# Filler products moved and added around the first phases of a pooled mixture-of-experts layer

## The edit

Five of the 24 fillers at the head go away, and six stand between the halo products and the first pooling products. Ahead of the ranks there are ten fillers in place of six, ahead of the one-hot gather fourteen in place of eight. Eight new fillers of 320 columns stand behind the last gate and up unit of round 0, ahead of the product that lists the slots of expert 0 and of the transposes of the gates; they read `value`, so they stand behind a wait for its parts, and write columns of `ps_y` that nobody reads.

```diff
-WARM = 24
+WARM = 19
+WARM_POOL = 6
+WARM_SECOND = 8
 WARM_ROUTE = 5
 WARM_NORM = 6
-WARM_CHOSEN = 6
-WARM_PLACE = 8
+WARM_CHOSEN = 10
+WARM_PLACE = 14
...
             hots = hot[:].rearrange("p t n -> p (t n)")
+            values = value[:].rearrange("p t e c q -> p (t e c q)")[:, 0:NT * S]
...
+            warm(WARM_POOL, ps_gu[:, 3, :], gu_bias[:])
             pool_rows(0)
             pool_rows(1)
             mix_rows(0)
...
                     if k == KD - 1 and first:
+                        pe.wait_ge(gate_parts, 2 * PARTS - 1)
+                        warm(WARM_SECOND, ps_y[:, 1, BANK - NT * S:], values)
                         pe.wait_ge(hot_step, 4)
                         list_slots(listed_0).then_inc(hot_used, 1)
```

## What the kernel has to compute

```python
def _pool_mixer(x, w, scale):
    ...
    for g, win in enumerate(POOL_WINDOWS):
        c = slice(g * POOL_GROUP, (g + 1) * POOL_GROUP)
        csg = cs[:, :, c]
        lagged = jnp.concatenate([jnp.zeros((b, win - 1, POOL_GROUP), F32), csg[:, :l - win + 1]], axis=1)
        count = jnp.minimum(jnp.arange(1, l + 1), win).astype(F32)
        outs.append((csg[:, 1:] - lagged) / count[None, :, None] - xf[:, :, c])
    pooled = jnp.stack(outs, axis=2).astype(x.dtype)
    y = jnp.einsum('blgc,gce->blge', pooled, w).reshape(b, l, d)
    return y * scale

def _moe(x, router_w, router_b, wgu, bgu, wd, bd):
    ...
    logits = (jnp.einsum('td,ed->te', xt, router_w, preferred_element_type=F32) + router_b.astype(F32))
    top_v, top_e = lax.top_k(logits, TOP_K)
    gates = jax.nn.softmax(top_v, axis=-1)
    ...
    def _expert_block(args):
        xb, e = args
        gu = xb @ wgu[e] + bgu[e]
        gate = jnp.minimum(gu[:, :D_EXPERT], SWIGLU_LIMIT)
        up = jnp.clip(gu[:, D_EXPERT:], -SWIGLU_LIMIT, SWIGLU_LIMIT)
        hdn = (up + 1.0) * gate * jax.nn.sigmoid(gate * SWIGLU_ALPHA)
        return hdn @ wd[e] + bd[e]
    ...

def reference(...):
    ...
        h = _layer_norm(DEEPNORM_ALPHA * h + y, ln_g[i, 0], ln_b[i, 0])
        y = _moe(h, router_w[i], router_b[i], moe_wgu[i], moe_bgu[i], moe_wd[i], moe_bd[i])
        h = _layer_norm(DEEPNORM_ALPHA * h + y, ln_g[i, 1], ln_b[i, 1])
    return h[:, N_META:]
```

## Where the time went without the edit

| what | us |
|---|---|
| median of 3 runs (lowest, highest) | 1199.2 (1197.85, 1205.93) |
| profiled execution, its time | 1199.35 |
| its span in the trace | 1197.6 |
| TensorE busy | 1178.6 (98%) |
| VectorE busy | 1072.4 (90%) |
| ScalarE busy | 861.8 (72%) |
| share of TensorE in the chain that ended last | 97% |
| 24 fillers at the head: start, length | 1.36, 7.12 |
| of them the last 12, in the timeline from 5.73 | 2.75 |
| 16 halo products: start, length | 8.41, 2.00 |
| 16 pooling products of block 2: start, length | 19.86, 1.95 |
| first mix: start, length | 16.30, 3.72 |
| 8 fillers ahead of the gather: start, length | 48.70, 0.61 |

### Profiler output for the unedited kernel

How to read it: one execution, slowest core, us unless ns; L and a number is a source line. 1 busy time by engine, 2 the same in 40 slices (tenths; PEclk the granted TensorE clock), 3 DMA queues, 4 the chain that set the end, 5 groups by cost and what they waited for, 6 DMA issues and landing times.

```text
span 1197.6 us, 18322 instructions
## 1 busy us (share of the span) xinstructions
PE 1178.6 (98%) x5797; PEld 958.9 (80%) x5798; DVE 1072.4 (90%) x821; ACT 861.8 (72%) x558; POOL 210.1 (18%) x104
## 2 busy tenths in 40 slices
PE   9999999999999999999999999999999999999995
PEld 7878888888888888888888888888888888888883
DVE  5889899999999999999999999998999999999996
ACT  2567777777777777777777777777777777777773
POOL 0000222211222221022222112222211122222100
PEclk9999999999999999999999999999999999999998
DMA  9999999999999999999999999999999999999962
GB/s 334 412 379 370 394 377 345 391 410 383 330 379 400 403 363 399 370 372 390 371 382 355 384 393 353 353 363 371 341 405 355 393 401 377 373 398 401 337 228 71
DMA packets 88467, 437.28 MB, mean 365 GB/s; under 512 B 12858, under 2 KB 14778, under 8 KB 55680
## 3 DMA queue, kind: packets, MB, share of 16 engines
q1 hardware_dynamic: 78448, 415.97, 90.0%
q0 software_dynamic: 8704, 17.28, 6.4%
q10 hardware_dynamic: 1296, 3.80, 0.9%
HBM read 421.93 MB, written 16.32 MB: 366 GB/s over the span
## 4 chain that ended last, share of the span: by engine, by line
PE 97%; DVE 2%; DMA 1%; issue 0%; SPq 0%; DVEq 0%; ACT 0%
PE ps_gu L420 20%; PE ps_gu L421 19%; PE ps_gu L423 19%; PE ps_y L438 10%; PE ps_y L440 9%; PE ps_y L444 9%; PE ps_t L397 3%; PE ps_gu L405 1%; PE ps_gu L1399 1%; DMA xin<-in_x 1%; PE ps_t L1486 1%; PE ps_y L1413 1%; PE ps_t L1413 1%; DVE low L1039 0%; PE ps_t L472 0%; PE ps_gu L390 0%
## 5 line engine op out<-in xcount | busy, mean ns | idle before, releaser
L1039 DVE TENSOR_TENSOR low<-gu_ring,high 128x2048 fp32r<-128x2048 f32 x260 | 593.2, 2289 | 57.8 <-ACT high L649 57.4
L649 ACT ACTIVATE high<-gu_ring 128x2048 fp32r<-128x2048 f32 x260 | 498.7, 1919 | 160.4 <-PE ps_gu L423 126.5
L420 PE MATMUL ps_gu<-high,xt_high 128*128 128x512 f32 x1024 | 408.3, 399 | 0.5 <-DVE low L1039 0.5
L421 PE MATMUL ps_gu<-low,xt_high 128*128 128x512 f32 x1024 | 399.4, 390 | 0.0
L1039 DVE TENSOR_TENSOR low<-wd_ring,high 128x2048 fp32r<-128x2048 f32 x124 | 283.8, 2289 | 36.9 <-ACT high L649 36.9
L649 ACT ACTIVATE high<-wd_ring 128x2048 fp32r<-128x2048 f32 x124 | 237.8, 1918 | 75.4 <-PE ps_gu L423 75.4
L423 PE MATMUL ps_gu<-high,xt_low 128*128 128x512 f32 x1024 | 274.4, 390 | 0.0
L420 PEld LDWEIGHTS ps_gu<-high,xt_high 128*128 128x128 f32 x1024 | 192.6, 188 | 44.9 <-issue 7.0
L423 PEld LDWEIGHTS ps_gu<-high,xt_low 128*128 128x128 f32 x1024 | 192.2, 188 | 41.2
L421 PEld LDWEIGHTS ps_gu<-low,xt_high 128*128 128x128 f32 x1024 | 192.5, 188 | 37.3
L842 POOL DMA_INDIRECT xg<-h_rows,gidx x31 | 60.7, 1959 | 817.6 <-issue 817.6
(11 more groups left out here) (204 smaller groups left out, 555.8 us busy)
## 6 DMA issues: line engine op xcount, KB each, us to landing
gu_ring<-in_moe_wgu SPq DMA_DIRECT2D x256, 1024.0 KB, 8.3
wd_ring<-in_moe_wd SPq DMA_DIRECT2D x124, 1024.0 KB, 7.5
gu_ring<-in_moe_wd SPq DMA_DIRECT2D x4, 1024.0 KB, 7.7
acc_rows<-h SPq DMA_DIRECT2D x5, 512.0 KB, 22.2
xin<-in_x SPq DMA_DIRECT2D x4, 512.0 KB, 9.9
gu_bias<-gu_bias_parts SPq DMA_DIRECT2D x128, 3.0 KB
h_rows<-h ACTq DMA_DIRECT2D x4, 512.0 KB, 8.9
gu_ring<-acc_rows SPq DMA_DIRECT2D x4, 512.0 KB, 9.0
```

What stands on the lines that cost most here:

```text
L420: nc.tensor.matmul(ps_gu[0:MC, n, :], xt_high[:, k, :], high[:, s, cols], start=False, stop=False)
L421: nc.tensor.matmul(ps_gu[0:MC, n, :], xt_high[:, k, :], low[:, s, cols], start=False, stop=False)
L649: nc.scalar.activation(high[:, ring_slot(e, unit), :], raw(e, unit), ACT.Copy).then_inc(high_ready, 1)
L1039: nc.vector.tensor_tensor(low[:, s, :], raw(e, unit), high[:, s, :].bitcast(F32), ALU.subtract)\
```

## Measured

New time over old: 0.9956, so close to no change.

| | before | after |
|---|---|---|
| median of 20 executions | 1199.83 us | 1197.97 us |
| lowest, highest | 1197.65, 1208.99 | 1197.11, 1200.06 |
| executions above 1205 us | 8 of 20 (median 1207.54) | none |
| median of the others | 1198.36 us | 1197.97 us |
| profiled execution, time and span | 1199.35, 1197.6 | 1199.0, 1197.1 |

The ratio of the times is 0.9956, with a 95% interval from 0.9939 to 0.9974: faster, by less than 1%. It isn't the quotient of the two medians (0.9984), which says little here, because the times of before form two groups, about 9 us apart, and their median lies in the quicker one; the quotient of the means is 0.9967 (1198.07 and 1202.06 us). The change has emptied the slower group.

A forecast was written before the change was run, and what follows sets the result against it. TensorE was taken to set the time, with only the first 83 us open to change. The head's gain turned idle and other fillers fit gaps, summing to 0 us within about 0.5: 1199.0 us, range 1196.0 to 1202.5.

The forecast's parts named there:

- the rounds lie on TensorE: Whole kernel: waits lie on TensorE for 97% of the span, busy at full clock from round 1; only first 83 us count.
- the half clock at the head costs nothing: Pooling of blocks 0 and 1: full clock saves up to 1.8 us, but the first mix waits for late pool weights.
- five fillers fewer let the halo products start about 1.1 us earlier: Head: 12 fillers took 2.75 us just before the halo products, so five fewer start these about 1.1 us earlier.
- the 0.3 us allowed: Start of the pooling, at 10.89 us when rows of x land: no delay or up to 0.3 us from six fillers.
- the idle time is 1.6 us ahead of the first mix: Ahead of the first mix: the pooling's gain becomes about 1.6 us of TensorE idle time; the mix comes when it did.
- The danger named for the slower side: Mixing of blocks 0 and 1: new idle time drops the clock, some 4 us at half speed, 2 to 3 us more.
- the fillers ahead of the ranks, ahead of the gather and behind round 0 fit into the gaps: Added 0.5, 0.3 and 1.1 us of fillers fit into idle gaps of 0.94, 0.55 and 1.27 us.
- in none of them did the clock fall before: Gaps ahead of the ranks, ahead of the gather and behind round 0: the clock did not fall there before the change.
- the sum of 0 us: Whole change: head gain becomes idle time and the other fillers fit into gaps, so 0 us, within about 0.5.

## Looking back

### Why the prediction was wrong

The prediction was 1199.0 us, between 1196.0 and 1202.5 us, with no difference to be measured. The median of 1197.97 us lies in that range, but the kernel became faster, and by more than the uncertainty (ratio 0.9956, from 0.9939 to 0.9974). The point is close because the forecast describes the quicker executions, whose median went from 1198.36 to 1197.97 us; the gain lies in the slower ones, which it left out.

The main cause of the gain: more fillers ahead of the ranks and of the gather end the executions in which TensorE's clock drops to 1.2 GHz around the ranks and stays there through the gather. Of the kernel before, 8 of 20 executions were slower, by 1207.54 - 1198.36 = 9.2 us; 8/20 of 9.2 us is 3.7 us, nearly all of the 4.0 us between the two means (1202.06 and 1198.07 us). No slower execution of that kernel itself was profiled. The clock was seen to drop in a slower execution with the head changed alone and in one without fillers in the two gaps. The mean granted clock says the same of the kernel before: 0.985 to 0.989 in the 30 slower executions that have it on record, 0.994 to 0.997 in the 27 quicker ones. As an estimate from the trace, half clock from 48.7 to 69.2 us takes 0.5 x 20.5 / 1206.8 = 0.008 off the mean. With the four extra fillers ahead of the ranks and the six ahead of the gather alone, 0 of 12 executions were above 1205 us; with either of the two alone 0 of 11 and 0 of 12; with no fillers there at all, and the rest of the change kept, 12 of 12.

Point by point:

- That the rounds lie on TensorE and the change touches only the first 83 us was right. From the first product of round 1 to the end it is 1115.2 us before, 1197.1 - 81.78 = 1115.3 us after, and 1115.2 us in a slower execution.
- That the half clock at the head costs nothing was right. The pooling became 1.6 us shorter (5.47 to 3.87 us) from one profiled execution to the other, and the first mix still started 1.48 us after VectorE had begun to scale the second half of the pool weights, which came late from memory; in all eight profiled executions this was 1.48 or 1.49 us. That the fillers keep the clock whole there isn't shown: in four profiled executions with the old head it was whole too. With the old head and the clock whole in the pooling, the mix came at 16.31 us, with the clock at half at 16.30 us. In the profiled execution after the change it came 0.6 us earlier, because the scaling began 0.6 us earlier, when the weights had landed; with the old head that moment lay anywhere from 14.40 to 14.83 us. With the head changed alone the kernel took 1203.92 us in the median, ratio 1.0005, with 6 of 12 executions above 1205 us.
- That five fillers fewer let the halo products start about 1.1 us earlier was too much: it was 0.58 us (8.41 to 7.83 us), as they then waited 0.50 us for their rows. The six fillers took 1.47 us, as reckoned, and the pooling began 0.15 us later, within the 0.3 us allowed.
- That the idle time is 1.6 us ahead of the first mix was too much. It was 0.77 us: the fillers and the later start of the pooling (11.04 in place of 10.89 us) take some of it, and the mix came earlier. The danger named for the slower side, that the clock falls in that idle time and costs 2 to 3 us in the mix, was not seen in any trace (1.00 from 16 to 20 us).
- That the fillers ahead of the ranks, ahead of the gather and behind round 0 fit into the gaps was right. The gaps shrank to 0.40, 0.21 and 0.17 us, and the way from the first mix to round 1 stayed at 66.1 us. Fillers behind round 0's last unit alone left 8 of 12 executions above 1205 us.
- The step that failed is "in none of them did the clock fall before", said of the three gaps that these fillers shorten. It was read from one profiled execution, which was of the quicker group. The times of before were at hand and spoke against it: 1197.85, 1199.2 and 1205.93 us, when nothing in that single trace explains 8 us of spread. From that step the sum of 0 us followed, and the gain of the middle fillers, which is a matter of how often and not of how long, never entered it.

Why it costs 9 us and not one or two: once fallen, the clock stays at 1.2 GHz through the whole gather. In the profiled execution with the head changed alone the clock fell at 48.7 us and was whole at 69.2 us, while TensorE was busy nearly all the time from 50.02 us on; the 56 gather products of 80 columns took 12.21 us in place of 6.46 us. Before the rise the gate and up products of 512 columns had run from 64.7 us on. In the one without fillers in the two gaps they had run from 64.2 us on, and the clock was whole at 66.4 us. The Trainium skill says, in "TensorE: Matmul & The Clock Gate", section "What's actually happening", that "the default state is throttled, and activity releases the throttle". The trace agrees in part: the clock rose again while TensorE worked, but before that it stayed at 0.50 from 55 to 65 us with TensorE busy for the whole of that stretch. At the head of the kernel before, the half clock ended at 15.2 us, while pooling products of 128 columns ran. What decides when the clock rises stays open.

Why only in some executions: the same page says in the same section that the activity monitor runs free of the kernel's start, so that the point of a transition differs from run to run. That fits 38 slower executions in 77 of one and the same kernel, with the same gaps, but no run here measured that phase. It also stays open why either of the two sets of fillers suffices: each leaves the other gap as it was (0.54 us or 0.94 us). With the head changed alone the clock fell at 48.7 us, before the fillers ahead of the gather begin, so those can't have prevented a fall like that one; whether they shorten it was not traced.

### What to carry to other kernels

When the times of one kernel fall into two groups, profile both groups before weighing a change: the question is what moves executions between them, and one trace of the quicker group says nothing on it. Fillers in short gaps can be worth far more than the length of the gaps: here the two gaps were 0.94 and 0.55 us long, and a fall of the clock around them cost 9.2 us, because dense work followed at half speed for 17 to 19 us. A fall of the clock in work that is followed by a wait for a transfer cost nothing here (the first mix at 16.30 us with it and at 16.31 us without).

### What the runs showed of the hardware that was not expected

- In one trace the clock fell 0.2 us behind a gap of 0.94 us on TensorE that lay between fillers of 320 columns and ranks of 32 columns, and with gaps of 0.94 and 0.55 us 38 of 77 executions were slower. In another it fell within the second of two gaps of 1.76 and 1.00 us, and with these 12 of 12 were slower. In the profiled execution of before it fell at 11.8 us, 0.9 us after a gap of 0.48 us.
- The half clock lasted from 48.7 to 69.2 us in one trace and from 49.3 to 66.4 us in the other, under a TensorE that was busy nearly all the time from the gather on.
- A gap of 1.27 us at the end of round 0, behind four transposes of 128 columns and ahead of products of 512 columns, left the granted clock at 1.00 in the profiled execution of before (busy 0.15 us of the stretch from 81 to 82 us).
